# Order of the sample's two halves at the start of a hybrid backbone layer on eight cores

### What does this kernel compute?

```python
shift_a, scale_a, gate_a, shift_f, scale_f, gate_f = silu(cond) @ w_mod + b_mod
h = rms(x, g_attn_pre) * (1 + scale_a) + shift_a
cq, ckv, kr, u, v = split(h @ w_in)                 # 256, 128, 32, 512, 512
u, v = gelu(u), gelu(v)
q = rms(cq, g_q) @ w_uq                             # 8 heads x (64 + 32 rotary)
ckv = rms(ckv, g_kv);  k, val = expand(ckv, kr, w_ukv)   # sample: also cached ckv, kr
attn = softmax(q k^T) val                           # sample: 1280 keys a head; prompt: 256
sgu = u * (w_sgu mixed with layernorm(v) over chunks of 128 positions + b_sgu)
x = x + gate_a * rms(concat(attn, sgu) @ w_o, g_attn_post)
f = square(relu((rms(x, g_ffn_pre) * (1 + scale_f) + shift_f) @ w_ff1)) @ w_ff2
x = x + gate_f * rms(f, g_ffn_post)                 # out: x, and ckv, kr of the prompt
```

### Which lines change?

The own half S now goes first: its tokens are the first load, and its front and latent products run with nothing of O ahead of them. O's tokens are asked for behind the projection weights, just ahead of the u weights. O's squares stand on ScalarE behind S's first u product, its normalising on VectorE there too, its transposes beside the u products n = 5 to 7, and its latent products at n = 7; its latents' transposes, the value tiles 6 to 9 and the last keys of head pair 0 come in the first steps of the long attention (x), whose first ten steps are in another order, so that heads 0 and 1 begin with the six key tiles that exist. P0's squares and normalising (y) move from the projections into the attention. P0's tokens are asked for after modulation blocks 4 and 5, P1's after block 11. The broadcast rows of the spatial gating are asked for when block 3 is multiplied, and the gate rows when the u weights have landed. Value tiles of S are now all evicted by ScalarE, and the cache's context is transposed beside the v products. Buffers move so that both halves live side by side.

```diff
+    ORDER = ["S", "O", "P0", "P1"]
...
-    BESIDE = {"S": [[], [], q_[0:2] + V_[0:2], q_[2:4] + V_[2:4], q_[4:6] + V_[4:6], q_[6:8] + [("r", 0)], [("r", 1)] + V_[6:8] + [("K", (0, 0))],
-                    V_[8:10] + [("K", (0, 512)), ("K", (0, 1024))]],
+    h_ = [("h", kc) for kc in range(8)]
+    BESIDE = {"S": [[], [], [("ctx", 0)] + q_[0:2] + V_[0:1], q_[2:4] + V_[1:3], q_[4:6] + [("r", 0)] + V_[3:4], q_[6:8] + V_[4:5] + h_[0:2], [("r", 1)] + h_[2:5] + V_[5:6],
+                    h_[5:8] + [("K", (0, 0)), ("K", (0, 512))] + [("lat", t) for t in range(4)]],
...
-    LATE_K = [(p, c0) for p in (1, 2, 3) for c0 in (0, 512, 1024)]
+    LATE_K = [(p, c0) for p in (1, 2, 3) for c0 in (0, 512, 768)]
+    OTHER = [V_[6:8], V_[8:10], [("K", (0, 768))]]
...
+    def width(g, c0):
+        return 256 if g == "S" and c0 == 512 else 512
...
+        if g == "S":
+            at.update({V_[6]: 7, V_[7]: 6, V_[8]: 7, V_[9]: 6, ("K", (0, 768)): 7})
...
-        return [(h, i) for h in range(8) for i in range(5)] if g == "S" else [(h, 0) for h in range(8)]
+        if g == "S":
+            return [(0, 0), (0, 1), (0, 2), (1, 0), (1, 1), (1, 2), (0, 3), (0, 4), (1, 3), (1, 4)] + [(h, i) for h in range(2, 8) for i in range(5)]
+        return [(h, 0) for h in range(8)]
...
-    WEAVE = {"S": ["m", "k", "m", "k", "k", "m", "", "m", "s", "s", "m", "ks", "m", "ks", "f", "m", "kf", "m", "f", "f", "m", "kf", "m", "kf", "f", "m", "kf", "m", "f", "f",
-                   "m", "f", "m", "f", "", "m", "", "m", "f", ""],
-             "P0": ["oo", "offf", "offf", "sffs", "sfffs", "off", "oo", "oo"],
+    WEAVE = {"S": ["m", "x", "x", "x", "x", "mk", "ky", "ky", "my", "ys", "ms", "y", "ms", "kys", "m", "kf", "mk", "f", "m", "f", "m", "kf",
+                   "m", "kf", "m", "kf", "m", "f", "m", "f", "m", "f", "m", "f", "m", "f", "f", "f", "", ""],
+             "P0": ["oo", "offf", "offf", "sffs", "sffs", "off", "oo", "oof"],
...
+        if g == "O":
+            return Q[BANK["S"][kind, i[0]]]
...
+    def latent_bank(g):
+        return Q[7] if g == "O" else S[0]
...
         def latents(g):
-            b = S[0]
+            b = latent_bank(g)
...
+        def other():
+            latents("O")
+            yield
+            for pieces in OTHER:
+                for kind, k in pieces:
+                    pe.wait_ge(*latent_bank("O").out_dve.at(("ckvT", "O")))
+                    if kind == "V":
+                        build_V("S", k)
+                    else:
+                        build_K("S", *k)
+                yield
...
+                    if kind == "ctx":
+                        context()
+                    if kind == "h":
+                        next(others_h)
+                    if kind == "lat":
+                        next(others_lat)
...
-                    for k in (VTILES[g] - 1, VTILES[g] - 2):
+                    for k in (5, 4) if g == "S" else (3, 2):
...
+                if (g, h, i) == ("S", 0, 3):
+                    pe.wait_ge(*kr_dve.at(("O", "all")))
+                    for k in (8, 9):
+                        pe.wait_ge(*beside(g, "V", k).out_act.at(("V", g, k)))
...
-        run(front_h("O"))
         run(front_h("S"))
-        run(front_lat("O"))
         run(front_lat("S"))
-        context()
-        latents("O")
         for g in ("S", "P0", "P1"):
...
-            square("O", t)
-        x_rstd("O")
+            square("S", t)
+        x_rstd("S")
...
-                if nxt and n >= 4:
+                if nxt == "P1" and n >= 4:
                     square(nxt, i)
-            if nxt:
+                if nxt == "O" and n == 4:
+                    for t in range(4):
+                        square("O", t)
+                    x_rstd("O")
+            if nxt == "P1":
                 x_rstd(nxt)
+            if nxt == "O":
+                lat_rstd("O")
...
+        def normalised(g):
+            for t in range(4):
+                square(g, t)
+                yield
+            x_rstd(g)
...
+            if (j, c) == (4, 0):
+                dve.wait_ge(*lat_dve.at(("O", "krb")))
...
+                if g == "S" and n == 4:
+                    x_norm("O")
+            if g == "S":
+                lat_stats_O()
+                lat_norm("O")
...
-            nxt = {"S": "P0", "P0": "P1"}.get(g)
-            if nxt:
-                x_norm(nxt)
+            if g == "P0":
+                x_norm("P1")
+        def other():
+            evac_latents("O")
+            dve.wait_ge(*latent_bank("O").out_dve.at(("ckvT", "O")))
+            for i in range(1, 4):
+                cp = dve.tensor_copy(KTs[i][64:96, 768:1280], KTs[0][64:96, 768:1280])
+            cp.then_inc(kr_dve.mark(("O", "all")))
...
-        x_dma("O")
+        x_dma("S")
...
-        x_dma("S")
         pool.dma_start(out=w_lat_bf[:], in_=w_lat).then_inc(w_lat_in.mark("w", 16), 16)
...
+        x_dma("O")
         pool.dma_start(out=w_u_bf[:], in_=w_u).then_inc(w_u_in.mark("w", 16), 16)
...
-        pool.wait_ge(*xnb_dve.at(("O", 3)))
-        x_dma("P0")
         pool.wait_ge(*xnb_dve.at(("S", 3)))
         for j in range(4, 12):
             if j >= 6:
                 pool.wait_ge(*mod_bank(j - 2).full.at(("gate", j - 2, 1) if (j - 2) // 2 % 3 == 2 else ("mod", j - 2, 1)))
             mod_dma(j)
-            if j == 8:
-                pool.wait_ge(*xnb_dve.at(("P0", 3)))
-                x_dma("P1")
+            if j == 5:
+                pool.wait_ge(*xnb_dve.at(("O", 3)))
+                x_dma("P0")
+        pool.wait_ge(*xnb_dve.at(("P0", 3)))
+        x_dma("P1")
         pool.wait_ge(*Q[6].full.at(("gate", 11, 1)))
         pool.dma_start(out=w_o_bf[:], in_=w_o).then_inc(w_o_in.mark("w", 16), 16)
...
-        sp.dma_start(out=gkv_bc[:], in_=g_kv.partition_broadcast(128)).then_inc(bc_in.mark(0, 16), 16)
+        sp.dma_start(out=gkv_bc[:], in_=g_kv.partition_broadcast(128)).then_inc(kv_in.mark("all", 16), 16)
+        sp.wait_ge(*mod_bank(3).full.at(("mod", 3, 1)))
         sp.dma_start(out=gsgu_bc[:], in_=g_sgu.partition_broadcast(128)).then_inc(bc_in.mark(1, 16), 16)
         sp.dma_start(out=beta_bc[:], in_=beta_sgu.partition_broadcast(128)).then_inc(bc_in.mark("all", 16), 16)
+        sp.wait_ge(*w_u_in.at("w"))
         gate_rows_dma(4)
         gate_rows_dma(5)
```

More of the change, by code:

```diff
@@ L203, in build_program @@
     XNB = {g: put("U" if g == "S" else "K", 0, "xnb" + g, [128, 4, D], BF16) for g in ("O", "S", "P0", "P1")}
-    HT = {g: put("R" if g == "O" else "L", 0, "hT" + g, [128, 8, 512], BF16) for g in ("O", "S", "P0", "P1")}
+    HT = {g: put("T" if g == "O" else "L", 0, "hT" + g, [128, 8, 512], BF16) for g in ("O", "S", "P0", "P1")}
     catT = [put("M%d" % i, 0, "catT%d" % i, [128, 8, 512], BF16) for i in range(2)]
@@ L212, in build_program @@
     lat = put("O", 7.75, "lat", [128, 4, 448], F32)
-    lat_o = put("N", 2, "lat_o", [128, 4, 192], F32)
-    bnl_o = put("N", 1, "bnl_o", [128, 4, 6], F32)
-    agg_o = put("N", 1.25, "agg_o", [128, 4, 2], F32)
+    lat_o = put("G", 0, "lat_o", [128, 4, 192], F32)
+    bnl_o = put("G", 6, "bnl_o", [128, 4, 6], F32)
+    agg_o = put("G", 6.25, "agg_o", [128, 4, 2], F32)
     cc_ld = put("N", 0, "cc_ld", [128, 2, 128], BF16)
@@ L253, in build_program @@
     gp_in = [sig("gp%d_in" % i) for i in range(2)]
+    kv_in = sig("kv_in")
     bc_in = sig("bc_in")
@@ L452, in context @@
         def context():
+            b = beside("S", "ctx", 0)
             pe.wait_ge(*ctx_in.at("in"))
             pe.wait_ge(*const.at("ck_zero"))
-            claim(S[0], "ctx")
+            claim(b, "ctx")
             for t in range(2):
-                pe.transpose(S[0].ap.bitcast(BF16)[:, t * 128:(t + 1) * 128], cc_ld[:, t, :], ident_bf[:, :])
+                pe.transpose(b.ap.bitcast(BF16)[:, t * 128:(t + 1) * 128], cc_ld[:, t, :], ident_bf[:, :])
             for t in range(2):
-                mm = pe.transpose(S[0].ap.bitcast(BF16)[0:96, 1024 + t * 128:1024 + (t + 1) * 128], ck_ld[:, t, :], ident_bf[:, :])
-            mm.then_inc(S[0].full.mark("ctx"))
+                mm = pe.transpose(b.ap.bitcast(BF16)[0:96, 512 + t * 128:512 + (t + 1) * 128], ck_ld[:, t, :], ident_bf[:, :])
+            mm.then_inc(b.full.mark("ctx"))
         def front_h(g):
-            pe.wait_ge(*xnb_dve.at((g, 3)))
             for kc in range(8):
+                if kc == 0:
+                    pe.wait_ge(*xnb_dve.at((g, 3)))
                 b = bank_of("h", g, kc)
@@ L497, in latents @@
                 pe.transpose(b.ap.bitcast(BF16)[:, t * 128:(t + 1) * 128], ckvn[:, t, :], ident_bf[:, :])
+            pe.wait_ge(*const.at("ck_zero"))
             pe.wait_ge(*lat_dve.at((g, "krb")))
             for t in range(4):
-                mm = pe.transpose(b.ap.bitcast(BF16)[0:96, 1024 + t * 128:1024 + (t + 1) * 128], krb[:, t, :], ident_bf[:, :])
+                mm = pe.transpose(b.ap.bitcast(BF16)[0:96, 512 + t * 128:512 + (t + 1) * 128], krb[:, t, :], ident_bf[:, :])
             mm.then_inc(b.full.mark(("ckvT", g)))
```

(117 more changed lines are left out.)

36 lines of the change are left out of this document (14 added, 22 removed).

### What does the profiler show before the change?

How to read it: one execution, slowest core, us unless ns; L and a number is a source line. 1 busy time by engine, 2 the same in 40 slices (tenths; PEclk the granted TensorE clock), 3 DMA queues, 4 the chain that set the end, 5 groups by cost and what they waited for, 6 DMA issues and landing times.

```text
span 712.5 us, 12117 instructions; the slowest of 8 cores (703.1 to 712.5 us)
## 1 busy us (share of the span) xinstructions
PE 581.7 (82%) x3847; PEld 354.0 (50%) x3913; DVE 325.4 (46%) x681; ACT 322.2 (45%) x669; POOL 41.4 (6%) x84
## 2 busy tenths in 40 slices
PE   0034696886988796976899999999999999999994
PEld 0024342333444452433456666666667666666662
DVE  4823668442467657756453253234225225325223
ACT  4116265577567835578435234333324414423222
POOL 8022000010010000010101000000000000000000
PEclk9999798899999989999899999999999999999998
DMA  7999950389538034181999900001001001001001
GB/s 189 158 216 162 231 90 0 64 132 228 109 55 201 0 60 79 60 178 20 165 164 173 184 32 36 1 2 60 2 1 60 2 1 60 1 1 60 1 1 59
DMA packets 15275, 58.78 MB, mean 82 GB/s; under 512 B 3196, under 2 KB 4976, under 8 KB 11248
## 3 DMA queue, kind: packets, MB, share of 16 engines
q0 software_dynamic: 9504, 48.32, 35.5%
q1 hardware_dynamic: 5712, 9.70, 4.6%
HBM read 86.80 MB, written 6.95 MB: 132 GB/s over the span
## 4 chain that ended last, share of the span: by engine, by line
PE 61%; DMA 15%; DVE 8%; issue 7%; ACT 7%; POOL 1%; DVEq 0%; ACTq 0%; POOLq 0%
PE ps L708 21%; PE ps L694 20%; DMA wmA<-w_mod 6%; DMA wmB<-w_mod 5%; DMA w<-w_ff 4%; PE ps L598 4%; PE ps L483 3%; PE ps L533 2%; PE ps L436 2%; PE ps L539 1%; PE ps L551 1%; PE ps L469 1%; ACT PT L936 1%; PE ps L647 1%; PE ps L630 1%
## 5 line engine op out<-in xcount | busy, mean ns | idle before, releaser
L694 PE MATMUL ps<-h2T,w 128*128 128x256 bf16 x1536 | 196.3, 273 | 3.2 <-ACT rl L961 1.4
L708 PE MATMUL ps<-w,hid 128*128 128x512 bf16 x727 | 185.6, 379 | 2.2
L694 PEld LDWEIGHTS ps<-h2T,w 128*128 128x128 bf16 x1536 | 149.5, 98 | 58.6 <-issue 5.8
L1403 DVE TENSOR_TENSOR hid<-rl 128x256 bf16<-128x256 f32 x192 | 80.7, 423 | 182.1 <-ACT rl L961 175.2
L961 ACT ACTIVATE rl<-ps 128x256 f32<-128x256 f32 x192 | 73.5, 384 | 189.4 <-PE ps L694 181.2
L708 PEld LDWEIGHTS ps<-w,hid 128*128 128x128 bf16 x768 | 73.4, 98 | 56.2
L936 ACT ACTIVATE PT<-ps 128x1024 bf16<-128x1024 f32 x56 | 56.6, 1020 | 11.1 <-PE ps L630 10.6
L598 PE MATMUL ps<-w_o_bf,catT 128*128 128x512 bf16 x182 | 47.6, 406 | 1.2 <-DVE h2T L1364 0.6
L426 PE MATMUL ps<-sT,wmA 128*128 128x2 bf16 x128 | 4.4, 165 | 40.1 <-DMA wmA<-w_mod 26.9
L598 PEld LDWEIGHTS ps<-w_o_bf,catT 128*128 128x128 bf16 x192 | 19.8, 104 | 21.9 <-issue 5.8
L1376 DVE TENSOR_TENSOR catT<-ps,rec 64x512 bf16<-64x512 f32 x24 | 16.5, 687 | 28.4 <-ACT rec L932 28.3
(11 more groups left out here) (255 smaller groups left out, 676.4 us busy)
## 6 DMA issues: line engine op xcount, KB each, us to landing
w<-w_ff POOLq DMA_DIRECT2D x16, 1024.0 KB, 15.8
wmB<-w_mod POOLq DMA_DIRECT2D x8, 1024.0 KB, 14.4
wmA<-w_mod POOLq DMA_DIRECT2D x4, 1024.0 KB, 29.7
xfP<-xp POOLq DMA_DIRECT2D x8, 512.0 KB, 26.1
xfO<-xs POOLq DMA_DIRECT2D x4, 512.0 KB, 9.3
xfS<-xs POOLq DMA_DIRECT2D x4, 512.0 KB, 45.0
w_o_bf<-w_o POOLq DMA_DIRECT2D x1, 2048.0 KB, 17.5
x<-xs POOLq DMA_DIRECT2D x4, 512.0 KB, 17.6
```

Source lines behind the costliest of these rows:

```text
L694: mm = pe.matmul(b.ap[:, 0:256], w1[fc // 4][:, kc, (fc % 4) * 128:(fc % 4 + 1) * 128], h2T[sg % 2][:, kc, :], start=kc == 0, stop=kc == 7)
L708: mm = pe.matmul(b.ap, hid[r][:, i * 128:(i + 1) * 128], w2[fc // 4][:, fc % 4, half * 512:(half + 1) * 512], start=fc == 0, stop=fc == 31)
L1403: dve.tensor_tensor(out=hid[n % NH][:, :], in0=rl[fc % 2][:, :], in1=rl[fc % 2][:, :], op=ALU.mult).then_inc(hid_dve.mark((sg, fc)))
```

### How fast was the old version?

| | |
|---|---|
| time, median of 3 runs | 720.93 us (718.41 to 723.75) |
| profiled execution, its time | 713.84 us |
| its span, slowest core | 712.5 us (cores 703.1 to 712.5) |
| mean granted TensorE clock, by core | 0.956 to 0.962 |
| PE busy | 581.7 us (82%) |
| DVE busy | 325.4 us (46%) |
| ACT busy | 322.2 us (45%) |
| DMA | 58.78 MB, mean 82 GB/s |

### What did the forecast say?

The first 208 us were taken as bound by modulation weights, the halves' shared front, then projections and long attention. Attention starting 14 to 17 us earlier and 2 us won in it were summed to about 18 us: 703 us, from 695 to 714.

### Faster or slower?

New time over old: 0.9887, so faster.

The changed kernel takes 712.72 us (median of 4 runs, 710.88 to 714.24), against 720.49 before (4 runs, 718.41 to 723.75): 0.9887 of the time before, 95% interval 0.984 to 0.9934. It is 8 us faster, where 18 were forecast. Executions in which one die shows a lower clock and a time some per cent longer are left out of all times and ratios here. The ratios and their intervals are those of the recorded comparison, and differ by up to 0.001 from the quotient of the two medians beside them.

What follows compares the result with a forecast made beforehand.

Steps and rivals of the forecast that it cites:

- the price of the other half behind the front: Behind the front: the other half's added work costs 2 to 4 us beside the u products; long attention still 2 us won.
- The front: Start of the kernel: own half's latent products end at some 62 us instead of 78.5, moving everything by 16 us.
- the term for the rows: Queue ahead of the u weights: without the broadcast rows these land at 80 to 84 us, not 84.1; 0 to 4 us.
- The order's own gain: At the u products: own half loaded first brings 16 us; with the rows gone too, 16 to 20 us earlier.
- The price beside the u products: Beside the u products: other half's transposes, latents and statistics give back 2 to 4 us; attention starts 14 to 17 us earlier.
- The long attention: Stage of 79 us: 7.3 us of modulation-weight waits mostly go, ScalarE's added work costs some 5 us; 2 us won.
- The rival: Other half's chain, serial in in-order queues, takes about 24 us where u weights give 16: 729 us; chance of slower 0.04.

### Why was the prediction half right?

The main cause of the gain is that the broadcast rows left the way of the first loads, not the order of the halves. With the rows alone asked for later, in the kernel before, the ratio was 0.9866 (0.9832 to 0.9901); with the rest of the change alone, the rows put back to the start, it was 1.0008 (0.9991 to 1.0025).

The step that failed is the price of the other half behind the front. The forecast let it cost 2 to 4 us beside the u products and still counted 2 us won in the long attention; measured are 8.4 and 9.5 us lost, together as much as the order had won. That the kernel became faster all the same, as forecast, is luck: the gain came from the rows, which the forecast had put at 0 to 4 us.

1. **The front: right for the order, wrong for the rows.** The forecast took the end of the modulation's weights, 49.7 us, for a fixed point, added 12 us for the own half's transposes and latent products, and so had them end at 62 us. With the rows put back that is what happened: 63.7 us (median of the cores), the weights having landed at 49.1. But the point was not fixed. In the changed kernel the weights landed at 39.5 us and the latent products ended at 53.5. SyncE's queue moved 1.69 MB in the first 50 us of the kernel before, nearly all of it the six row loads, and took 14.6% of the DMA engines' time; with the rows alone moved, the four blocks land 11 us and the u products start 8.8 us earlier. The Trainium skill's page "DMA: Bandwidth & Descriptors" says in "Issuing engines are not separate DMA queues" that loads started by different engines run on the same 16 DMA engines and interleave; the queues' shares in this trace agree (75.8% for the weights' queue beside 14.6% for SyncE's in the kernel before, and 90.5% beside 2.2% in the changed one). What was mis-sized is the term for the rows: 0 to 4 us, measured 9.

2. **The order's own gain: right at the u products.** The forecast had 16 us for the order, and up to 20 with the rows. The order alone brought 17.5 us there (99.2 to 81.7 us), both together 23.2 us.

3. **The price beside the u products: 2 to 4 us forecast, 8.4 measured.** The term was for the other half's transposes, latents and statistics, and the forecast gave no working for it. (16 to 20 less 2 to 4 is also 12 to 18 us, not the 14 to 17 that the forecast went on with.) PE is busy 5.5 us longer in this stretch (19.8 us against 14.3, means of the cores): the transposes and latent products alone are 5.8 us of PE, some other pieces moved out, and the clock stood at half for 11.3 us instead of 3.1. Its waits are 3.1 us longer (8.5 against 5.4 us). The chain ahead of the transposes (four squares on ScalarE, a table load of 1.28 us, the scale, normalising on VectorE) starts behind the first u product, though the tokens had been there for more than 10 us, and PE, which works in order, waits 7.2 us for it, while waits of 5.2 us that were there before are gone. With the squares and the normalising one place earlier, the stretch was 3.5 us shorter, not 7, because ScalarE's chain then holds up a query's eviction.

4. **The long attention: 2 us won forecast, 9.5 lost.** This is the larger part of the step that failed. The forecast read its length as 79 us, from a modulation product 9.7 us behind the first score; it was 87 us (median of the cores). Its gain was argued from the waits for modulation weights, which were to go. They were 7.3 us on the core of the page before, the most of all eight cores (0.6 to 7.3); as a mean over the cores they were 4.2 us before and 4.2 after. In both kernels a block is asked for only once the block two ahead of it has been multiplied, which may be why; no run tested it. What came in, in means over the cores, is 7.3 us of waits (14.6 to 21.9 us) and 3.3 us of PE at work (71.8 to 75.1 us). Of the waits, 3.7 us are for the eviction of the other half's latents, which stood on VectorE behind four instructions that nothing needed yet; with these moved behind it the wait was 1.4 us, and the attention took 94.0 us instead of 96.7. Another 3.3 us are for ScalarE's probabilities (5.3 to 8.6 us), since ScalarE has more work there: 65.8 us of it busy instead of 60.0. With the squares of the prompt group almost taken away that wait was 5.8 us and the attention 2.5 us shorter. Neither run showed a change of the time beyond the intervals. The longer work of PE is moved products and a lower clock; no run tells them apart.

5. **The rival** that the forecast named, a serial chain for the other half that takes 24 us where the u weights give 16, was the right mechanism, though it was priced to make the kernel slower, at 729 us. With the rows put back the stages from the first u product to the first prompt product are 17 us longer than before (124.1 us against 107.0), which is what the order had won (17.5 us), and that kernel took 716.8 us against 716.3.

What stays open: what would take away the rest of the longer attention; which of the six row loads matter; and whether the order, with the other half's normalising earlier and the layer norm's last step later, beats the rows alone (0.9824, interval 0.9793 to 0.9856, against 0.9866, 0.9832 to 0.9901).

### What carries over to other kernels?

A change with several parts needs a price for each: the small part, two waits ahead of some loads of rows, was all of the gain here, and the large one came to nothing. When work is moved off the front of a kernel into a stage that seems to have room, follow its whole chain through every in-order queue it enters; here it crossed ScalarE, VectorE and PE, and held up PE although ScalarE and VectorE were busy for only 11.8 and 10.7 of the 20 us around it (80 to 100 us, slowest core). A load that is needed late should be asked for late, on whatever queue it is, as long as early loads bind, as they did here.

### What did the runs show of the hardware?

Rows put on all partitions by SyncE's queue delayed the weights on GpSimd's queue by somewhat more than their share of the bytes. An estimate from the traces: 1.56 MB less (1.69 to 0.13) at that window's mean of 180 GB/s is 8.7 us. The four modulation blocks landed 10 to 11 us earlier (50.0 to 39.5, and to 38.9 with the rows alone moved).

Which core is the slowest changes between executions of one kernel. Core 3 of the changed kernel took 712.1 us at a mean granted clock of 0.939 in the profiled execution, the longest of the eight, and 704.9, 701.7 and 709.8 us at 0.949, 0.956 and 0.941 in the other three. It had been the fastest core of the kernel before (703.1 us at 0.962), and all other cores got faster with the change; a page of the slowest core alone would have shown no gain.
